# Norm outputs of a two-layer hybrid decoder transposed by DMA within SBUF

## The chip, the cores and the metric

One Trainium2 chip, eight cores. Each core runs the same program on its own share of the batch: one prompt of 2048 tokens and 16 sample sequences of 4 tokens, 2112 tokens in 17 tiles (16 of 128 rows, the last of 64). Nothing passes between cores. The metric is the device time of the slowest core, in microseconds (us).

## The reference, cut to what matters

Two layers, each a mixer and an MLP, each followed by a layer norm over 1024 features. Layer 0 mixes by gated linear attention, layer 1 by a gated short convolution:

```python
def layer_norm(x, g, b):
    mu = jnp.mean(xf, axis=-1, keepdims=True)
    var = jnp.mean(jnp.square(xf - mu), axis=-1, keepdims=True)
    return ((xf - mu) * lax.rsqrt(var + LN_EPS) * g + b).astype(x.dtype)

def mlp(x, w_up, w_down):
    return jnp.square(jax.nn.relu(x @ w_up)) @ w_down

def trunk(x, ...):
    for i in range(DEPTH):
        h, s = gla_mixer(x, ...) if i % N_MIXERS == 0 else conv_mixer(x, ...)
        x = layer_norm(ALPHA * x + h, ln1_g[i], ln1_b[i])
        x = layer_norm(ALPHA * x + mlp(x, mlp_w_up[i], mlp_w_down[i]), ln2_g[i], ln2_b[i])
    return x, ...
```

So there are four norms, called sites 0 to 3: behind the attention, behind the MLP of layer 0, behind the convolution, behind the MLP of layer 1. The outputs of sites 0, 1 and 2 (the inner norms) are inputs of a further matrix product; that of site 3 is the result.

## The kernel before, in words

The residual stream lies in SBUF as rows: `xr`, 17 tiles of 128 tokens by 1024 features, float32. A matrix product needs its input with the features on the partitions. That copy is `xT`: 128 partitions, 8 chunks of 128 features, 2112 tokens, bf16. Each inner norm has to bring its result from `xr` to `xT`.

The work is written out by hand as one program per engine, with semaphores between them (`inc` and `at` give and find their counts; L83 is the helper that waits). An engine, and the DMA queue that it issues, works in the order in which its program is written.

A norm stage goes tile by tile. TensorE: `z_product` (L692) multiplies a tile by a 1024x1024 weight, 16 matmuls of 512 columns into a pair of PSUM banks, three pairs in turn. VectorE: `z_evac` (L1142) adds the result to `xr`, `norm_center` of the tile before (L1151) and `norm_out` of the tile before that (L1159), with the gain and bias rows in `rowA` and `rowB`. ScalarE: `sum_squares` (L1390 to L1396) for the variance. POOL: `casts` (L385) writes the finished tile as bf16 to one of two buffers, `xn[t % 2]`. TensorE: `n_transpose` (L707) turns the tile with 8 transposes into PSUM bank 4 or 7, four tiles behind the product (`LAG`). ScalarE: `xT_out` (L1401) copies the bank to `xT`. The last four tiles of a site are transposed between the first groups of the next product (`pending`).

The product after sites 0 and 2 is the MLP's first: four passes, each `up_product` (L424) over five blocks of 424 tokens (the last 416) by 8 groups of 8 matmuls, then a `z_product` for the 17 tiles. Only the first pass waits for `xT`: at the first group of a block, for the last tile that the block touches (tiles 3, 6, 9, 13, 16). The product after site 1 is the convolution's: 8 weight slices, each over the five blocks by three groups (also L424); its first slice waits in the same way. Site 0 follows the output product of the attention, site 1 the last down pass of the MLP, site 2 the convolution's output product.

SP issues plain loads and stores. After the loads of `xr` (L287), for sites 1 to 3, it waits for the last tile of the site before and loads the next gain and bias rows (L250, L251), then the convolution's state in (L293) or out; last the stores of the result. POOL issues the weight loads (L319) into a ring of four slabs, each when the slab's last user is done; in its program they stand before and behind the casts of a site, not among them.

Of the kernel before, what the change touches and what calls it, by code (L numbers as in the profile page):

```python
# [12 lines left out]
NCH = 8  # L13
# [81 lines left out]
def write_program(nc, first):  # L95
# [24 lines left out]
    with ExitStack() as st:  # L120
# [118 lines left out]
        def sync_program():  # L239
# [33 lines left out]
            for t in range(NT):  # L273
# [12 lines left out]
                src = xp[128 * t:128 * t + 128, :] if t < 16 else xs[:, :]  # L286
                e.dma_start(out=xr[0:rows_of(t), t, :], in_=src).then_inc(*inc("xr%d" % t, by=16))  # L287
            for site in range(1, 4):
                q.wait_ge(*at("x", site - 1, NT - 1))
                rows_load(site)  # L290
                if site == 1:
                    q.wait_ge(*at("xc", 0, 16))
                    e.dma_start(out=scio[0:32, :], in_=scv[:, :]).then_inc(*inc("scin", by=16))  # L293
                if site == 2:
                    q.wait_ge(*at("cso", 1))
                    e.dma_start(out=cs[:, :], in_=scio[0:32, :]).then_inc(*inc("cs", by=16))
                    e.dma_start(out=cp[:, :], in_=scio[32:34, :]).then_inc(*inc("cp", by=16))
# [9 lines left out]
        def pool_program():  # L307
# [69 lines left out]
            def casts(site, first_t, last_t):  # L377
                for t in range(first_t, last_t):
                    r = rows_of(t)
                    q.wait_ge(*at("x", site, t))  # L380
                    if t >= 2:
                        q.wait_ge(*at("n_t", site, t - 2))
                    elif site:
                        q.wait_ge(*at("n_t", site - 1, 15 + t))
                    e.tensor_copy(out=xn[t % 2][0:r, :], in_=xr[0:r, t, :]).then_inc(*inc("xc", site, t))  # L385

            casts(0, 0, NT)
# [17 lines left out]
        def tensor_program():  # L405
# [292 lines left out]
                    also("slab_used", slab, of=("zm", site, qq, t))  # L698
                    also("slab_used", slab + 1, of=("zm", site, qq, t))

            def n_transpose(site, t):
                r = rows_of(t)
                q.wait_ge(*at("xc", site, t))
                b = put_bank((4, 7)[t % 2], "n_t", site, t)
                take(b)
                for c in range(NCH):
                    ins = e.transpose(out=pbb[b][:, c * 128:c * 128 + r], in_=xn[t % 2][0:r, c * 128:(c + 1) * 128], identity=identb[0:r, 0:r])  # L707
                ins.then_inc(*inc("n_t", site, t))
                busy[b] = [at("xT", site, t)]

            wo = lambda t: z_product(0, 0, H, WO, t, [at("ogT", 12 + t // 4)] if t < 16 else [at("ogTs", 3)])
            k = NSTEP
            scores(k - 1)
# [10 lines left out]
            og_transpose(k - 1)  # L724
            for t in range(4, NT):
                wo(t)
                n_transpose(0, t - LAG)
            pending = [(0, t) for t in range(NT - LAG, NT)]

            def up_product(l, qq):  # L730
                site = 2 * l
                for nb, (n0, nn) in enumerate(NB):
                    for m in range(NCH):
                        slab = UP(l, qq) + m // 4
                        b = put_bank((0, 1, 2, 3, 5, 6)[turn["u"] % 6], "up", l, qq, nb, m)
                        turn["u"] += 1
                        q.wait_ge(*at("slab", slab))
                        if qq == 0 and m == 0:
                            q.wait_ge(*at("xT", site, tiles_in(n0, nn)[-1]))
                        take(b)  # L740
                        group(b, nn, slab % NSLOT, m % 4, xT, n0).then_inc(*inc("up", l, qq, nb, m))
                        busy[b] = [at("hq", l, qq, nb, m)]
                        if pending and (m % 2 or nb):
                            n_transpose(*pending.pop(0))
                also("slab_used", UP(l, qq), of=("up", l, qq, 4, 7))
                also("slab_used", UP(l, qq) + 1, of=("up", l, qq, 4, 7))

            def mlp(l):
                site = 2 * l + 1
                for qq in range(4):  # L750
                    up_product(l, qq)
                    for t in range(NT):
                        nb = [i for i, (n0, nn) in enumerate(NB) if n0 <= 128 * t + rows_of(t) - 1 < n0 + nn][0]
                        z_product(site, qq, H, DN(l, qq), t, [at("hq", l, qq, nb, 7)])
                        if qq == 3 and l == 0 and t >= LAG:
                            n_transpose(site, t - LAG)

            mlp(0)
            pending = [(1, t) for t in range(NT - LAG, NT)]
            for m in range(NCH):  # L760
                q.wait_ge(*at("slab", CIN + m))
                for nb, (n0, nn) in enumerate(NB):
                    if m == 0:
                        q.wait_ge(*at("xT", 1, tiles_in(n0, nn)[-1]))
                    for j in range(3):
                        b = put_bank((0, 1, 2, 3, 5, 6)[turn["u"] % 6], "cv", j, m, nb)
                        turn["u"] += 1
                        take(b)
                        group(b, nn, (CIN + m) % NSLOT, j, xT, n0).then_inc(*inc("cv", j, m, nb))
                        busy[b] = [at(("cg", "Uany", "yT")[j], m, nb)]  # L770
                        if pending and j:
                            n_transpose(*pending.pop(0))
                    if m == 0 and nb == 3:
                        q.wait_ge(*at("scin"))
                        for a in range(2):
                            b = (4, 7)[a]
                            take(b)
                            for j in range(4):
                                ins = e.transpose(out=pb[b][:, j * 32:(j + 1) * 32], in_=scio[0:32, (a * 4 + j) * 128:(a * 4 + j + 1) * 128],
                                                  identity=ident[0:32, 0:32])  # L780
                            ins.then_inc(*inc("sc_t", a))
                            busy[b] = [at("Us_head", a)]
                also("slab_used", CIN + m, of=("cv", 2, m, 4))
            for t in range(NT):
                z_product(2, 0, H, CO, t, [at("yT", 7, [i for i, (n0, nn) in enumerate(NB) if n0 <= 128 * t + rows_of(t) - 1 < n0 + nn][0])])
                if t == 1:
                    q.wait_ge(*at("ust", 7))
                    q.wait_ge(*at("tails", 7))
                    for a in range(2):
# [3 lines left out]
                            ins = e.transpose(out=pb[b][0:34, j * 128:(j + 1) * 128], in_=ust[:, a * 4 + j, :], identity=ident[:, :])  # L793
                        ins.then_inc(*inc("cs_t", a))
                        busy[b] = [at("cso", a)]
                if t >= LAG:
                    n_transpose(2, t - LAG)
            pending = [(2, t) for t in range(NT - LAG, NT)]
            mlp(1)


# [361 lines left out]
        def scalar_program():  # L1163
# [161 lines left out]
                sum_squares(q, 0, t)  # L1325
            for t in range(4, NT):
                sum_squares(q, 0, t)
                xT_out(q, 0, t - LAG)

            def mlp(l, pending):  # L1330
                site = 2 * l + 1
                j = 0
                for qq in range(4):
                    for nb, (n0, nn) in enumerate(NB):
                        for m in range(NCH):
                            q.wait_ge(*at("up", l, qq, nb, m))
                            if j >= 4:
                                q.wait_ge(*at("hq_j", l, j - 4))
                            e.activation(out=sqt[j % 4][:, 0:nn], in_=pb[bank_of("up", l, qq, nb, m)][:, 0:nn], func=AF.Square).then_inc(*inc("sqr", l, j))  # L1339
                            j += 1  # L1340
                            if pending and (m % 2 or nb):
                                xT_out(q, *pending.pop(0))
                    if qq == 3:
                        for t in range(NT):
                            sum_squares(q, site, t)
                            if l == 0 and t >= LAG:
                                xT_out(q, site, t - LAG)

            mlp(0, [(0, t) for t in range(NT - LAG, NT)])
            pending = [(1, t) for t in range(NT - LAG, NT)]  # L1350
            for m in range(NCH):
                for nb, (n0, nn) in enumerate(NB):
                    i = 5 * m + nb
# [2 lines left out]
                    if i >= 2:  # L1356
                        q.wait_ge(*at("Uany", (i - 2) // 5, (i - 2) % 5))
                    e.activation(out=cgs[i % 2][:, 0:nn], in_=pb[bank_of("cv", 0, m, nb)][:, 0:nn], func=AF.Copy).then_inc(*inc("cg", m, nb))
                    if pending:
                        xT_out(q, *pending.pop(0))  # L1360
                    if pending:
                        xT_out(q, *pending.pop(0))
                    q.wait_ge(*at("Uany", m, nb))
                    if i >= 2:
                        q.wait_ge(*at("yT", (i - 2) // 5, (i - 2) % 5))
# [4 lines left out]
                    ins.then_inc(*inc("acc0", m, nb))  # L1370
            for t in range(NT):
                sum_squares(q, 2, t)
                if t >= LAG:
                    xT_out(q, 2, t - LAG)
            mlp(1, [(2, t) for t in range(NT - LAG, NT)])

        def sum_squares(q, site, t):
            e, r = q.e, rows_of(t)
# [15 lines left out]
            e.activation(out=s_[:, 3:4], in_=s_[:, 2:3], func=AF.Ln, scale=1.0 / D, bias=prm[0:r, P_LN:P_LN + 1]).then_inc(*inc("lnv", site, t))  # L1394
            q.wait_ge(*at("lnv", site, t))
            e.activation(out=s_[:, 4:5], in_=s_[:, 3:4], func=AF.Exp, scale=-0.5).then_inc(*inc("rstd", site, t))  # L1396

        def xT_out(q, site, t):
            e, r = q.e, rows_of(t)
            q.wait_ge(*at("n_t", site, t))  # L1400
            e.activation(out=xT[:, :, 128 * t:128 * t + r], in_=pbb[bank_of("n_t", site, t)].rearrange("p (c n) -> p c n", c=NCH)[:, :, 0:r],  # L1401
                         func=AF.Copy).then_inc(*inc("xT", site, t))

        sync_program()
        pool_program()
# [84 lines left out]
```

## Time and profile before

| | |
|---|---|
| time, median of 3 runs | 1637.5 us |
| lowest and highest run | 1635.17 us, 1842.87 us |
| the profiled execution | 1636.49 us |
| its span (slowest core, 3) | 1635.4 us |
| spans of the eight cores | 1627.9 to 1635.4 us |
| TensorE (PE) busy | 1563.8 us, 96% |
| VectorE (DVE) busy | 867.8 us, 53% |
| ScalarE (ACT) busy | 574.3 us, 35% |
| GpSimd (POOL) busy | 187.2 us, 11% |

One execution is profiled, on its slowest core; all times in its views count from the start of that core's span. PE is TensorE's matmuls, PEld its weight loads, SPq an engine's issuing of DMAs. "Busy" leaves out waiting, register and DMA-issuing instructions. The chain is followed back from the last instruction, at each step to what released it.

### The profile page before, as it was taken

How to read it: one execution, taken by the hardware profiler on the slowest of the kernel's cores; microseconds unless marked ns; L12 is line 12 of the kernel's file. 1: busy time of each engine (PE TensorE's matmuls, PEld its weight loads, DVE VectorE, ACT ScalarE, POOL GpSimd, SP SyncE). 2: the span in 40 equal slices, each digit the busy share in tenths (PEclk: the TensorE clock that was granted, in tenths of full speed). 3: DMA queues.
4: the chain of work that ended last, by engine and by line, in shares of the span. 5: the costliest groups of instructions: out<-in, count | busy, mean ns of one | idle time of the engine just before them, and what ended most of it. 6: DMA issues, size and time to landing. Idle time of an engine off the chain costs nothing.

```text
span 1635.4 us, 24979 instructions; the slowest of 8 cores (1627.9 to 1635.4 us)
## 1 busy us (share of the span) xinstructions
PE 1563.8 (96%) x8736; PEld 817.3 (50%) x8736; DVE 867.8 (53%) x1293; ACT 574.3 (35%) x1302; POOL 187.2 (11%) x217
## 2 busy tenths in 40 slices
PE   3899999986999999999999999999999999999997
PEld 1345555553554454454555555555554554544543
DVE  1236677665943343343349856569733433433469
ACT  1255665643741030130136622236620220310344
POOL 3341111001210000000012311002200000000000
PEclk9899999998999999999999999999999999999998
DMA  8834442366043113303303444330411330330214
GB/s 119 96 60 102 81 111 76 80 150 189 1 81 53 21 32 53 52 1 53 52 8 32 64 41 40 52 56 1 78 25 29 52 52 1 52 53 4 48 56 158
DMA packets 105519, 96.56 MB, mean 59 GB/s; under 512 B 37426, under 2 KB 97714, under 8 KB 105396
## 3 DMA queue, kind: packets, MB, share of 16 engines
q0 software_dynamic: 80528, 54.88, 24.8%
q1 hardware_dynamic: 24868, 40.08, 7.6%
q8 instruction: 73, 1.20, 0.3%
q14 instruction: 50, 0.41, 0.1%
HBM read 132.11 MB, written 17.70 MB: 92 GB/s over the span
## 4 chain that ended last, share of the span: by engine, by line
PE 89%; DMA 3%; DVE 3%; issue 2%; ACT 2%; POOL 1%; DVEq 0%; ACTq 0%; SPq 0%; POOLq 0%
PE pb L424 42%; PE pb L692 33%; PE pb L528 4%; PE pb L473 3%; DMA xin_s<-xp 3%; PE pb L707 1%; PE pb L635 1%; ACT sqo_s L1392 1%; DVE xr_s L1142 1%; PE pb L454 1%; DVE S_s L948 1%; PE pb L644 1%; PE pb L588 1%; PE pb L586 1%; DVE H_s L873 1%
## 5 line engine op out<-in xcount | busy, mean ns | idle before, releaser
L424 PE MATMUL pb<-xT_s,ring_s 128*128 128x424 bf16 (+2 forms) x3776 | 692.5, 344 | 0.0
L692 PE MATMUL pb<-ring_s,H_s 128*128 128x512 bf16 (+1 forms) x2720 | 600.1, 381 | 3.7 <-DVE ogp_s L980 2.9
L424 PEld LDWEIGHTS pb<-xT_s,ring_s 128*128 128x128 bf16 x3776 | 368.0, 98 | 307.4 <-issue 3.1
L692 PEld LDWEIGHTS pb<-ring_s,H_s 128*128 128x128 bf16 (+1 forms) x2720 | 266.7, 99 | 317.7 <-issue 12.5
L1339 ACT ACTIVATE sqt_s<-pb 128x424 f32<-128x424 f32 (+1 forms) x320 | 167.1, 523 | 634.1 <-PE pb L424 631.3
L1142 DVE SCALAR_TENSOR_TENSOR xr_s<-xr_s,pb 128x1024 f32<-128x1024 f32 (+1 forms) x170 | 207.4, 1220 | 255.7 <-PE pb L692 255.4
L1056 DVE SCALAR_TENSOR_TENSOR H_s<-pb,sqt_s 128x424 bf16<-128x424 f32 (+1 forms) x320 | 190.6, 597 | 258.1 <-ACT sqt_s L1339 257.8
L1151 DVE SCALAR_TENSOR_TENSOR xr_s<-xr_s,sm_s,rowA_s 128x1024 f32<-128x1024 f32 (+1 forms) x68 | 87.0, 1281 | 8.2 <-DMA rowB_s<-rows 8.2
L1159 DVE SCALAR_TENSOR_TENSOR xr_s<-xr_s,sm_s,rowB_s 128x1024 f32<-128x1024 f32 (+1 forms) x68 | 89.8, 1325 | 0.0
L1392 ACT ACTIVATE sqo_s<-xr_s,sm_s 128x1024 bf16<-128x1024 f32 (+1 forms) x68 | 78.1, 1148 | 6.4 <-ACT sm_s L1390 0.2
L385 POOL CAST xn_s<-xr_s 128x1024 bf16<-128x1024 f32 (+1 forms) x51 | 58.9, 1158 | 180.3 <-DVE xr_s L1159 166.4
L473 PE MATMUL pb<-ring_s,xT_s 128*128 128x512 bf16 x256 | 62.9, 403 | 2.5 <-DVE glT_s L818 2.1
L528 PE MATMUL pb<-ring_s,xT_s 128*128 128x256 bf16 x512 | 63.9, 280 | 0.0
L528 PEld LDWEIGHTS pb<-ring_s,xT_s 128*128 128x128 bf16 x512 | 48.9, 100 | 18.6 <-issue 11.3
L319 POOL DMA_DIRECT2D ring_s<-mlp_w_up x16 | 14.0, 880 | 382.6 <-PE pb L424 358.4
L319 POOL DMA_DIRECT2D ring_s<-mlp_w_down x16 | 14.0, 877 | 342.8 <-PE pb L692 342.8
L1401 ACT ACTIVATE xT_s<-pb 128x1024 bf16<-128x1024 bf16 (+1 forms) x51 | 50.3, 986 | 2.3 <-PE pb L707 1.8
L1366 ACT ACTIVATE acc_s<-U_s,prm_s 128x424 f32<-128x424 f32 (+1 forms) x40 | 25.4, 636 | 70.1 <-DVE U_s L1080 55.7
L848 DVE TENSOR_TENSOR rg_s<-stmp_s,rowA_s 128x512 bf16<-128x512 f32 x17 | 14.5, 850 | 62.9 <-ACT stmp_s L1220 62.9
L1390 ACT ACTIVATE sm_s<-sm_s 128x1 f32<-128x1 f32 (+1 forms) x68 | 13.8, 203 | 96.0 <-DVE xr_s L1142 95.9
L1095 DVE SCALAR_TENSOR_TENSOR acc_s<-U_s,prm_s,acc_s 128x424 f32<-128x424 f32 (+1 forms) x40 | 25.8, 645 | 40.4 <-ACT acc_s L1366 30.9
L707 PE MATMUL pb<-identb_s,xn_s 128*128 128x128 bf16 (+1 forms) x408 | 30.9, 219 | 13.4 <-POOL xn_s L385 12.4
(143 smaller groups left out, 997.7 us busy)
## 6 DMA issues: line engine op xcount, KB each, us to landing
ring_s<-mlp_w_up POOLq DMA_DIRECT2D x16, 1024.0 KB, 12.0
ring_s<-mlp_w_down POOLq DMA_DIRECT2D x16, 1024.0 KB, 13.0
S_s<-sg SPq DMA_DIRECT2D x32, 256.0 KB, 2.8
gs<-S_s SPq DMA_DIRECT2D x32, 256.0 KB, 2.3
xr_s<-xp SPq DMA_DIRECT2D x16, 512.0 KB, 10.1
yp<-xr_s SPq DMA_DIRECT2D x16, 512.0 KB, 2.7
ring_s<-conv_w_in POOLq DMA_DIRECT2D x24, 256.0 KB, 6.8
xin_s<-xp POOLq DMA_DIRECT2D x16, 256.0 KB, 7.8
```

What stands on the lines that cost most here:

```text
L385: e.tensor_copy(out=xn[t % 2][0:r, :], in_=xr[0:r, t, :]).then_inc(*inc("xc", site, t))
L424: ins = e.matmul(pb[b][:, 0:n], lhsT=ring[:, slot, c, m * 128:(m + 1) * 128], rhs=src[:, c, n0:n0 + n], start=(c == 0), stop=(c == NCH - 1))
L473: ins = e.matmul(pb[b][:, :], lhsT=src[:, c, n0:n0 + 128], rhs=ring[:, (R + a) % NSLOT, c, :], start=(c == 0), stop=(c == NCH - 1))
L528: ins = e.matmul(pb[b][:, 256 * i:256 * i + 256], lhsT=lhsT, rhs=ring[:, (QKV + h) % NSLOT, c, 256:512], start=(c == 0 and i == 0), stop=( ...
L692: ins = e.matmul(pb[p[a]][0:r, :], lhsT=src[:, c, 128 * t:128 * t + r], rhs=ring[:, (slab + a) % NSLOT, c, :], start=(c == 0), stop=(c == ...
L1056: e.scalar_tensor_tensor(out=H[:, m, n0:n0 + nn], in0=pb[bank_of("up", l, qq, nb, m)][:, 0:nn], scalar=0.0, in1=sqt[j % 4][:, 0:nn], op0=A ...
L1142: e.scalar_tensor_tensor(out=z, in0=z, scalar=ALPHA if qq == 0 else 1.0, in1=p[0:r, :], op0=ALU.mult, op1=ALU.add, **kw).then_inc(*inc("z" ...
L1151: q.e.scalar_tensor_tensor(out=xr[0:r, t, :], in0=xr[0:r, t, :], scalar=sm[0:r, t % 8, 1:2], in1=rowA[0:r, :], op0=ALU.add, op1=ALU.mult). ...
L1159: q.e.scalar_tensor_tensor(out=xr[0:r, t, :], in0=xr[0:r, t, :], scalar=sm[0:r, t % 8, 4:5], in1=rowB[0:r, :], op0=ALU.mult, op1=ALU.add). ...
L1339: e.activation(out=sqt[j % 4][:, 0:nn], in_=pb[bank_of("up", l, qq, nb, m)][:, 0:nn], func=AF.Square).then_inc(*inc("sqr", l, j))
L1392: e.activation(out=sqo[0:r, :], in_=xr[0:r, t, :], func=AF.Square, bias=s_[:, 1:2], accum_out=s_[:, 2:3]).then_inc(*inc("sumsq", site, t))
L1401: e.activation(out=xT[:, :, 128 * t:128 * t + r], in_=pbb[bank_of("n_t", site, t)].rearrange("p (c n) -> p c n", c=NCH)[:, :, 0:r], func=A ...
```

## The change

For the three inner norms the eight 128x128 blocks of a cast tile go from `xn` straight to `xT` by DMAs that transpose, issued by SP. TensorE's `n_transpose` and ScalarE's `xT_out` are gone from every place where they were called, with the lag and the pending tiles. POOL's cast of tile t waits for the transfers of tile t - 2 instead of TensorE's transposes. A tile's `xT` event is the arrival of its eighth block; the two buffers count on two semaphores. In SP's program the transposes of a site stand ahead of the load of the next rows. The rest is unchanged.

```diff
             for site in range(1, 4):
+                for t in range(NT):
+                    r = rows_of(t)
+                    q.wait_ge(*at("xc", site - 1, t))
+                    for c in range(NCH):
+                        e.dma_start_transpose(out=xT[:, c, 128 * t:128 * t + r], in_=xn[t % 2][0:r, 128 * c:128 * c + 128]
+                                              ).then_inc(*inc("xTd%d" % (t % 2), site - 1, t, c, by=16))
+                    also("xT", site - 1, t, of=("xTd%d" % (t % 2), site - 1, t, 7))
                 q.wait_ge(*at("x", site - 1, NT - 1))
                 rows_load(site)
...
                     if t >= 2:
-                        q.wait_ge(*at("n_t", site, t - 2))
+                        q.wait_ge(*at("xT", site, t - 2))
                     elif site:
-                        q.wait_ge(*at("n_t", site - 1, 15 + t))
+                        q.wait_ge(*at("xT", site - 1, 15 + t))
                     e.tensor_copy(out=xn[t % 2][0:r, :], in_=xr[0:r, t, :]).then_inc(*inc("xc", site, t))
...
-            def n_transpose(site, t):
-                r = rows_of(t)
-                q.wait_ge(*at("xc", site, t))
-                b = put_bank((4, 7)[t % 2], "n_t", site, t)
-                take(b)
-                for c in range(NCH):
-                    ins = e.transpose(out=pbb[b][:, c * 128:c * 128 + r], in_=xn[t % 2][0:r, c * 128:(c + 1) * 128], identity=identb[0:r, 0:r])
-                ins.then_inc(*inc("n_t", site, t))
-                busy[b] = [at("xT", site, t)]
...
             for t in range(4, NT):
                 wo(t)
-                n_transpose(0, t - LAG)
-            pending = [(0, t) for t in range(NT - LAG, NT)]
...
-                        if pending and (m % 2 or nb):
-                            n_transpose(*pending.pop(0))
...
-                        if qq == 3 and l == 0 and t >= LAG:
-                            n_transpose(site, t - LAG)
...
-                if t >= LAG:
-                    n_transpose(2, t - LAG)
-            pending = [(2, t) for t in range(NT - LAG, NT)]
...
-        def xT_out(q, site, t):
-            e, r = q.e, rows_of(t)
-            q.wait_ge(*at("n_t", site, t))
-            e.activation(out=xT[:, :, 128 * t:128 * t + r], in_=pbb[bank_of("n_t", site, t)].rearrange("p (c n) -> p c n", c=NCH)[:, :, 0:r],
-                         func=AF.Copy).then_inc(*inc("xT", site, t))
```

## Rows read from the trace of the kernel before

**Rows 1.** Busy us (share of the span) xinstructions, whole span, page
```profile
PE 1563.8 (96%) x8736; PEld 817.3 (50%) x8736; DVE 867.8 (53%) x1293; ACT 574.3 (35%) x1302; POOL 187.2 (11%) x217
```

**Rows 2.** The chain that ended last, shares of the span by line
```profile
PE pb L424 42%; PE pb L692 33%; PE pb L528 4%; PE pb L473 3%; DMA xin_s<-xp 3%; PE pb L707 1%; PE pb L635 1%; ACT sqo_s L1392 1%; DVE xr_s L1142 1%; PE pb L454 1%; DVE S_s L948 1%; PE pb L644 1%; PE pb L588 1%; PE pb L586 1%; DVE H_s L873 1%
```

**Rows 3.** Groups: line, engine, operation, tiles xcount | busy us, mean ns | idle before, releaser
```profile
L385 POOL CAST xn_s<-xr_s 128x1024 bf16<-128x1024 f32 (+1 forms) x51 | 58.9, 1158 | 180.3 <-DVE xr_s L1159 166.4
...
L1401 ACT ACTIVATE xT_s<-pb 128x1024 bf16<-128x1024 bf16 (+1 forms) x51 | 50.3, 986 | 2.3 <-PE pb L707 1.8
...
L707 PE MATMUL pb<-identb_s,xn_s 128*128 128x128 bf16 (+1 forms) x408 | 30.9, 219 | 13.4 <-POOL xn_s L385 12.4
```

**Rows 4.** The chain in order of time, sites 0 and 2: start us, us, what
```profile
396.24 5.74 PE pb L692 x16
401.98 0.45 PE pb L707 x8
402.42 3.45 PE pb L692 x16
...
458.69 45.76 PE pb L424 x256
...
1171.11 45.76 PE pb L424 x256
```

**Rows 5.** Timeline, site 0, TensorE and VectorE: start, us, operation [idle before <-releaser]
```profile
395.23 1.01 PE L707 MATMUL pb<-identb_s,xn_s 128*128 128x128 bf16 x8 [12.35 <-POOL xn_s L385]
...
402.16 1.22 DVE L1142 SCALAR_TENSOR_TENSOR xr_s<-xr_s,pb 128x1024 f32<-128x1024 f32 x1 [2.58 <-PE pb L692]
...
409.96 1.22 DVE L1142 SCALAR_TENSOR_TENSOR xr_s<-xr_s,pb 128x1024 f32<-128x1024 f32 x1 [0.28 <-PE pb L692]
```

**Rows 6.** SP's waits: releaser, us in total, times, longest
```profile
SPq L83 <- DVE xr_s L1159: 1055.8, 20, 469.5
```

**Rows 7.** Timeline of SP's issues, at the start and around site 0
```profile
3.38 0.43 SPq L247 DMA_DIRECT2D mseq_s<-cst  x1
...
382.92 5.19 SPq L287 DMA_DIRECT2D xr_s<-xp  x8
...
453.62 0.43 SPq L251 DMA_DIRECT2D rowB_s<-rows  x1
```

**Rows 8.** DMA issues: tiles, engine xcount, KB each, median us to landing
```profile
ring_s<-mlp_w_down POOLq DMA_DIRECT2D x16, 1024.0 KB, 13.0
...
gs<-S_s SPq DMA_DIRECT2D x32, 256.0 KB, 2.3
...
ring_s<-conv_w_in POOLq DMA_DIRECT2D x24, 256.0 KB, 6.8
...
gp<-S_s SPq DMA_DIRECT2D x4, 128.0 KB, 1.7
```

**Rows 9.** Timeline, the first cast of each site
```profile
393.02 1.95 POOL L385 CAST xn_s<-xr_s 128x1024 bf16<-128x1024 f32 x1 [35.87 <-DVE xr_s L1159]
...
866.95 1.04 POOL L385 CAST xn_s<-xr_s 128x1024 bf16<-128x1024 f32 x1 [8.56 <-DVE xr_s L1159]
...
1107.58 1.04 POOL L385 CAST xn_s<-xr_s 128x1024 bf16<-128x1024 f32 x1 [13.04 <-DVE xr_s L1159]
```

**Rows 10.** Timeline, site 1: TensorE from block 4 of the conv product on
```profile
938.02 52.25 PE L424 MATMUL pb<-xT_s,ring_s 128*128 128x416 bf16 x292
```

**Rows 11.** Busy us of the engines by stretch, then granted clock, DMA share, GB/s
```profile
396.00:402.00 6.00, 6.00 (x23) 2.33 (x21) 3.58 (x5) 2.85 (x6) 2.08 (x2) 0.61 0.78 278
402.00:440.00 38.00, 38.00 (x237) 19.59 (x235) 35.36 (x40) 27.01 (x57) 9.36 (x9) 1.00 0.00 1
```

**Rows 12.** Timeline: POOL's loads behind the casts, VectorE's first use of rowA
```profile
455.00 1.75 POOL L319 DMA_DIRECT2D ring_s<-mlp_w_down  x2
...
926.78 5.26 POOL L319 DMA_DIRECT2D ring_s<-conv_w_in  x6
...
860.83 1.28 DVE L1151 SCALAR_TENSOR_TENSOR xr_s<-xr_s,sm_s,rowA_s 128x1024 f32<-128x1024 f32 x1
```

More of the change, by code:

```diff
@@ L754, in mlp @@
                         z_product(site, qq, H, DN(l, qq), t, [at("hq", l, qq, nb, 7)])
-                        if qq == 3 and l == 0 and t >= LAG:
-                            n_transpose(site, t - LAG)
             mlp(0)
-            pending = [(1, t) for t in range(NT - LAG, NT)]
             for m in range(NCH):
@@ L770, in tensor_program @@
                         busy[b] = [at(("cg", "Uany", "yT")[j], m, nb)]
-                        if pending and j:
-                            n_transpose(*pending.pop(0))
                     if m == 0 and nb == 3:
@@ L1327, in scalar_program, with mlp @@
                 sum_squares(q, 0, t)
-                xT_out(q, 0, t - LAG)
-            def mlp(l, pending):
+            def mlp(l):
                 site = 2 * l + 1
@@ L1340, in mlp @@
                             j += 1
-                            if pending and (m % 2 or nb):
-                                xT_out(q, *pending.pop(0))
                     if qq == 3:
@@ L1345, in mlp @@
                             sum_squares(q, site, t)
[L1346 to L1350, printed above, removed]
+            mlp(0)
             for m in range(NCH):
@@ L1358, in scalar_program @@
                     e.activation(out=cgs[i % 2][:, 0:nn], in_=pb[bank_of("cv", 0, m, nb)][:, 0:nn], func=AF.Copy).then_inc(*inc("cg", m, nb))
[L1359 to L1362, printed above, removed]
                     q.wait_ge(*at("Uany", m, nb))
@@ L1372, in scalar_program @@
                 sum_squares(q, 2, t)
-                if t >= LAG:
-                    xT_out(q, 2, t - LAG)
-            mlp(1, [(2, t) for t in range(NT - LAG, NT)])
+            mlp(1)
         def sum_squares(q, site, t):
```

## The prediction

> **What bounds the kernel now.** I read the busy shares first: TensorE is busy for 96% of the 1635.4 us span, the next engine for 53% [rows 1]. The chain that ended last says the same by line: 42% and 33% lie on the two big products (L424, L692), and the transposes that the change removes (L707) are 1% of it [rows 2]. Then the groups by line, for what is to go: 408 matmuls at L707 and 51 copies at L1401, and the 51 casts that stay [rows 3]. TensorE sat idle 13.4 us ahead of L707, nearly all of it once.
>
> Next the stage itself, in the chain of site 0 (the merge behind the attention): one tile is 3.45 us of product and 0.45 us of transposes, TensorE without a gap, so the period is 3.90 us [rows 4]. The timeline of VectorE shows that it is only just behind: it is idle 0.28 us per tile, waiting for the product [rows 5]. So without transposes on TensorE the period can fall by 0.28 us only, not by 0.45.
>
> Last, who takes the work over: SP has nothing else to do in these stretches; 1055.8 us of its waiting is for finished norms [rows 6]. What it will need per transfer is the open price, and it decides the forecast.
>
> **What goes, if nothing else grew.** Per site about 12 tiles at 0.28 us, 3.4 us, and four transposes of 0.45 us among the first groups of the next product, 1.8 us: 5.2 us. At site 0 TensorE also waits 12.35 us for the first cast; that wait goes, but VectorE then sets the pace and gains only its 2.58 us idle at 402.16 [rows 5]. Sum 3 x 5.2 + 2.6 = 18.2 us, 1.1% of the time. The 51 copies of ScalarE go at no gain: ScalarE is busy 35% of the span [rows 1].
>
> **What comes.** Each tile now costs eight transfers, issued by SP one after the other, each 128x128 bf16, 32 KB: 51 x 8 = 408. Tile t is complete when its eighth has landed. POOL's cast of tile t+2 waits for that (two xn buffers), and the next product waits for a tile's xT by blocks of 424 columns: tiles 3, 6, 9, 13 and 16.
>
> The trace has no such transfer. Its price is bounded from below by what SP takes to issue a plain one: 0.43 us for 2 KB as for 512 KB, 0.65 us each in a run of eight loads (5.19 us) [rows 7]. That would hold if transfers overlap freely. From above I take each as a whole landing: a transfer out of SBUF on the same queue lands 1.7 us after its issue for 128 KB and 2.3 us for 256 KB [rows 8]. So eight cost between 3.4 and 18.4 us. The nearest row is the 128 KB one, four times as large. The line through both rows, 0.6 us per 128 KB, gives 1.7 - 0.6 x 96/128 = 1.25 us for 32 KB. I take this estimate, and that the queue finishes one transposing transfer before the next: 10.0 us per tile, against a stage period of 3.9. Nothing lowers it below the issue price; a loss above 2.3 us each I see no reason for.
>
> The Trainium skill weighs against the change at this point: its page VectorE: DVE Perf Modes (The three transpose paths) puts one 128x128 bf16 transpose by the DMA crossbar at 1309 ns. By that figure a tile takes 10.5 us and the estimate below would be 1912.6 us. No run here shows it yet.
>
> The transfers then form one chain per site, from the end of its first cast: 395.0, 868.0 and 1108.6 us [rows 9]. Seventeen tiles take 170 us. Against that stands the moment at which TensorE needs tile 16 today:
> - Site 0: the first up product has 40 groups; the last 32 start at 458.69 and take 45.76 us, 1.43 each [rows 4], so block 4 (group 32) starts at 458.69 + 24 x 1.43 = 493.0. Tile 16 lands at 395.0 + 170.0 = 565.0: 72.0 us late.
> - Site 1: the conv product uses a block in only three groups, so it runs through the blocks faster and needs tile 16 at 938.0 [rows 10]. It lands at 1038.0: 100.0 us late.
> - Site 2: like site 0, 1171.11 + 24 x 1.43 = 1205.4 [rows 4]; lands at 1278.6: 73.2 us late.
> Together 245.2 us. The waits at the earlier blocks lie inside these, since the last landing sets the end. The 18.2 us of gains vanish here: what TensorE saves ahead of a wait it only waits longer.
>
> After each wait TensorE starts at a lower clock. The trace has one such place: idle 12.35 us [rows 5], then a mean granted clock of 0.61 over 396 to 402 us, against 1.00 after it (half speed is the 1.2 GHz level) [rows 11], and the 16 matmuls took 5.74 instead of 3.45 us [rows 4]. That is 2.3 us, three times 6.9 us.
>
> What I cost at nothing, with its cover:
> - POOL's weight loads stand in its queue behind the casts. The last cast of site 0 waits for tile 14, so it ends at 395.0 + 150.0 + 1.0 = 546.0; two loads (1.75 us to issue [rows 12], 13.0 us to land [rows 8]) are there at 561, and the down product wants them at about 565.0 + 2.3 + 11.4 = 578.7. Some 18 us cover; without it every us is paid. At site 1 the first two conv slabs are loaded ahead of the casts; the next two follow the last cast, 868.0 + 151.0 = 1019.0, take 5.3 us to issue [rows 12] and 6.8 us to land [rows 8], and are there at 1031, ahead of tile 16.
> - SP's own loads of the next norm's rows move behind the transposes, from 453 us to about 565 us [rows 7]; they are wanted at 860.8 [rows 12]. The other two sites keep over 50 us as well.
> - Nothing is late next on ScalarE: its sum of squares doesn't wait for xT.
>
> The sum is made against the profiled execution: 1636.5 us, of which 1635.4 is the span and 1.1 lies around it; the median of the runs is 1637.5. 1636.5 + 245.2 + 6.9 = 1888.6 us, 15% slower. One us more or less per tile moves it by 3 x 17 = 51 us.
>
> **The rivals.**
> - *The transfers stream at issue pace (not slower).* SP hands out a plain transfer every 0.43 us, so a tile takes 3.4 us, under the period of 3.6 that VectorE leaves, and all 18.2 us are gained: 1618 us, within 2%. Its place is SP's queue, its condition a price per transfer. Site 1 pays first, from (938.0 - 868.0)/(17 x 8) = 0.51 us; sites 0 and 2 from 0.72 and 0.71. At the 0.65 us of the loads the sum is 88.4 - 70.0 + 2.3 - 13.0, about 8 us slower; past about 0.74 us each, 2% is passed. For it: the queue and the DMA engines are empty (DMA share 0.00 from 402 to 440 us [rows 11]). Against it: the smallest transfer out of SBUF lands only 1.7 us after its issue [rows 8], so at issue pace four must be under way at once, in a kind of which the trace shows none. The Trainium skill has a rule on this side: Advanced Engine Details and Errata (X-Bar Transpose (TRN2)) calls transposing transfers as fast as ordinary ones; by it this rival would hold. No run here shows it yet. Chance 0.11.
> - *Each transfer costs a full landing of 2.3 us.* Then 18.4 us per tile, 312.8 per site: 214.8 + 242.8 + 216.0 + 6.9 = 680.5, 2317 us. For it: no row of the trace moves data across partitions, so plain rows may flatter it. Against it: that row moves 256 KB, eight times as much. Chance 0.12 for 1.6 us each and more.
> - *The clock stays low.* While the product waits for tiles, TensorE works 11.4 us in every 33. If it stays at the lower level through the last block, that block takes twice as long: 11.4 us at sites 0 and 2, 4.3 at site 1, 27.1 in place of 6.9: 1909 us. Against it: after the one idle stretch here it was back at 1.00 within 6 us [rows 11]. Chance 0.07.
>
> **How the numbers follow.** The forecast (0.75 to 1.6 us per transfer) has 0.70, the rivals 0.11, 0.12 and 0.07. The range leaves out the streaming rival and the greater part of the landing rival, 0.2 in all: 1790 us (8.1 us per tile) to 2050 us (13.2 us per tile). A measurement of this kernel can tell about 2% from no change. Slower by more than that holds for the forecast, the clock, the landing: 0.89. Within 2% is the streaming rival: 0.10. Faster by over 2% would need more than the 18.2 us that there are: 0.01.
>
> **What would show it.** Right: on TensorE L707 is gone and the period of a norm stage is near 3.6 us; SP issues eight transfers back to back, some 10 us per tile; the first product after each site waits at blocks for transfers, longest in the conv product, and the waits sum to about 245 us; the remaining stages keep their lengths. Wrong: SP's eight take under 5 us (the price), or TensorE waits for weights behind POOL's casts rather than for xT (the cover), or norm stages lengthen before their product starts.

## The result, and the profile after

The changed kernel takes 1912.96 us (median of 4 runs) against 1637.02 us; the ratio is 1.1694 with a 95% interval of 1.1677 to 1.171. The medians include one slow run of each kernel (1842.87 and 1988.79 us; in the latter the cores of one die had a clock of 0.88 instead of 0.92), and the ratio and its interval leave these out. The profiled execution takes 1913.8 us, its span on the slowest core, 6, is 1912.8 us. Lines have moved: L424 is now L431, L692 is L699, L1142 is L1127, L385 is L392; L707 and L1401 are gone, and L293 is the transposing transfer.

Of the page of the changed kernel, first the busy time by engine, as in [rows 1], then the chain's shares by line, as in [rows 2]:

```profile
PE 1570.9 (82%) x8328; PEld 802.0 (42%) x8328; DVE 866.7 (45%) x1293; ACT 528.7 (28%) x1251; POOL 185.2 (10%) x217
...
PE pb L431 31%; SPq L293 27%; PE pb L699 21%; PE pb L535 3%; PE pb L480 2%; DMA xin_s<-xp 2%; PE pb L642 1%; ACT sqo_s L1365 1%; DVE xr_s L1127 1%; PE pb L461 1%; DVE S_s L933 1%; PE pb L651 1%; PE pb L595 0%; PE pb L593 0%; DVE H_s L858 0%
```

TensorE's busy time has hardly changed, but its share fell from 96% to 82%. Two changes nearly cancel in it: the 30.9 us of transposes [rows 3] are gone, and the matmuls of L431 are busy for 722.6 us, where those of L424 were for 692.5, as they now run at a lower clock between the waits (see below). 27% of the chain is now SP's queue at L293, a line that the kernel before did not have.

The new line by itself: instructions (least, median, largest ns), who waits for it, and from issue to landing:

```profile
L293 SPq DMA_TRANSPOSE xT_s<-xn_s x408: 1088/1233/3300, 392.8 to 1477.7; - x136
...
  POOL xn_s L392: 423.3, 46
  PE pb L431: 275.3, 14
DMA to landing us min/median/max: 2.2/2.3/11.2
```

The 275.3 us for which TensorE waited are nearly the whole difference: the two profiled executions lie 277.3 us apart. Each transfer holds SP for 1.23 us, and lands 2.3 us after its issue. The end of site 1 in the chain shows both: SP starts the next transfer 1.27 us after the one before, and the last one needs 2.37 us to land, its own hold included:

```profile
1124.21 1.23 SPq L293
1125.44 0.04 issue
1125.48 2.37 DMA xT_s<-xn_s
```

SP's timeline gives the three chains, as eight transfers per tile without a break:

```profile
392.84 178.62 SPq L293 DMA_TRANSPOSE xT_s<-xn_s  x136
571.56 0.53 SPq L250 DMA_DIRECT2D rowA_s<-rows  x1
...
950.14 176.56 SPq L293 DMA_TRANSPOSE xT_s<-xn_s  x136
...
1301.59 177.33 SPq L293 DMA_TRANSPOSE xT_s<-xn_s  x136
```

And TensorE's timeline shows who pays: at site 0 each block of 64 matmuls waits for its last tile, at site 1 each block of 24 from the second on (the last row runs on into the following slice), at site 2 again the last of the five:

```profile
437.96 13.11 PE L431 MATMUL pb<-xT_s,ring_s 128*128 128x424 bf16 x64 [5.61 <-DMA xT_s<-xn_s]
468.59 13.15 PE L431 MATMUL pb<-xT_s,ring_s 128*128 128x424 bf16 x64 [17.52 <-DMA xT_s<-xn_s]
500.33 14.33 PE L431 MATMUL pb<-xT_s,ring_s 128*128 128x424 bf16 x64 [18.59 <-DMA xT_s<-xn_s]
541.17 14.39 PE L431 MATMUL pb<-xT_s,ring_s 128*128 128x424 bf16 x64 [26.50 <-DMA xT_s<-xn_s]
572.81 13.72 PE L431 MATMUL pb<-xT_s,ring_s 128*128 128x416 bf16 x64 [17.25 <-DMA xT_s<-xn_s]
...
1023.61 6.65 PE L431 MATMUL pb<-xT_s,ring_s 128*128 128x424 bf16 x24 [25.70 <-DMA xT_s<-xn_s]
1054.30 6.66 PE L431 MATMUL pb<-xT_s,ring_s 128*128 128x424 bf16 x24 [24.04 <-DMA xT_s<-xn_s]
1095.28 6.66 PE L431 MATMUL pb<-xT_s,ring_s 128*128 128x424 bf16 x24 [34.31 <-DMA xT_s<-xn_s]
...
1128.09 12.24 PE L431 MATMUL pb<-xT_s,ring_s 128*128 128x416 bf16 x52 [25.55 <-DMA xT_s<-xn_s]
...
1480.26 13.96 PE L431 MATMUL pb<-xT_s,ring_s 128*128 128x416 bf16 x64 [16.94 <-DMA xT_s<-xn_s]
```

The norm stage itself became shorter. VectorE's timeline at site 0, against [rows 5], has two successive additions of a product 3.53 us apart, with no idle time between, where it was 3.90 us:

```profile
400.83 1.21 DVE L1127 SCALAR_TENSOR_TENSOR xr_s<-xr_s,pb 128x1024 f32<-128x1024 f32 x1
...
404.36 1.21 DVE L1127 SCALAR_TENSOR_TENSOR xr_s<-xr_s,pb 128x1024 f32<-128x1024 f32 x1
```

### The profile page after: what moved, and what is told of

Its sections match the earlier page's. It is cut to its first block, busy times and chain, and to the rows that moved or that the text cites. A ratio compares the mean times of both kernels' runs of the same rounds, so it can differ in the third digit from the quotient of the medians.

```text
span 1912.8 us, 24433 instructions; the slowest of 8 cores (1890.4 to 1912.8 us)
## 1 busy us (share of the span) xinstructions
PE 1570.9 (82%) x8328; PEld 802.0 (42%) x8328; DVE 866.7 (45%) x1293; ACT 528.7 (28%) x1251; POOL 185.2 (10%) x217
## 4 chain that ended last, share of the span: by engine, by line
PE 62%; SPq 27%; DMA 3%; DVE 3%; issue 3%; ACT 2%; POOL 1%; DVEq 0%; ACTq 0%; POOLq 0%
PE pb L431 31%; SPq L293 27%; PE pb L699 21%; PE pb L535 3%; PE pb L480 2%; DMA xin_s<-xp 2%; PE pb L642 1%; ACT sqo_s L1365 1%; DVE xr_s L1127 1%; PE pb L461 1%; DVE S_s L933 1%; PE pb L651 1%; PE pb L595 0%; PE pb L593 0%; DVE H_s L858 0%
## 5 line engine op out<-in xcount | busy, mean ns | idle before, releaser
L431 PE MATMUL pb<-xT_s,ring_s 128*128 128x424 bf16 (+2 forms) x3776 | 722.6, 354 | 276.4 <-DMA xT_s<-xn_s 275.3
L431 PEld LDWEIGHTS pb<-xT_s,ring_s 128*128 128x128 bf16 x3776 | 376.3, 100 | 611.3 <-issue 321.5
L699 PE MATMUL pb<-ring_s,H_s 128*128 128x512 bf16 (+1 forms) x2720 | 594.8, 381 | 9.8 <-DVE xr_s L1127 6.1
L699 PEld LDWEIGHTS pb<-ring_s,H_s 128*128 128x128 bf16 (+1 forms) x2720 | 268.0, 99 | 332.9 <-issue 20.4
L1127 DVE SCALAR_TENSOR_TENSOR xr_s<-xr_s,pb 128x1024 f32<-128x1024 f32 (+1 forms) x170 | 206.9, 1217 | 243.4 <-PE pb L699 243.3
L392 POOL CAST xn_s<-xr_s 128x1024 bf16<-128x1024 f32 (+1 forms) x51 | 56.5, 1109 | 483.1 <-DMA xT_s<-xn_s 423.3
L1065 DVE TENSOR_TENSOR U_s<-pb,cgs_s 128x424 f32<-128x424 f32 (+1 forms) x40 | 23.4, 585 | 130.5 <-PE pb L431 126.7
L1337 ACT ACTIVATE cgs_s<-pb 128x424 f32<-128x424 f32 (+1 forms) x40 | 20.9, 522 | 159.8 <-PE pb L431 159.8
```

What stands on the lines that cost most here:

```text
L431: ins = e.matmul(pb[b][:, 0:n], lhsT=ring[:, slot, c, m * 128:(m + 1) * 128], rhs=src[:, c, n0:n0 + n], start=(c == 0), stop=(c == NCH - 1))
L699: ins = e.matmul(pb[p[a]][0:r, :], lhsT=src[:, c, 128 * t:128 * t + r], rhs=ring[:, (slab + a) % NSLOT, c, :], start=(c == 0), stop=(c == ...
L1127: e.scalar_tensor_tensor(out=z, in0=z, scalar=ALPHA if qq == 0 else 1.0, in1=p[0:r, :], op0=ALU.mult, op1=ALU.add, **kw).then_inc(*inc("z" ...
```

## The experiments

Theory A is that a transposing transfer has a price of its own on SP's queue, paid per transfer. Against it stand B, a price per byte; a price that any small transfer has; and a pace set by landing and buffers.

**One transfer per tile.** The same bytes, an eighth of the transfers:

```diff
-                    for c in range(NCH):
-                        e.dma_start_transpose(out=xT[:, c, 128 * t:128 * t + r], in_=xn[t % 2][0:r, 128 * c:128 * c + 128]
-                                              ).then_inc(*inc("xTd%d" % (t % 2), site - 1, t, c, by=16))
+                    e.dma_start_transpose(out=xT[:, :, 128 * t:128 * t + r], in_=xn[t % 2][0:r, :]
+                                          ).then_inc(*inc("xTd%d" % (t % 2), site - 1, t, by=16))
...
```

> Each tile goes in one transfer of 128x1024 instead of eight of 128x128; the same bytes move, everything else is the change. Theory A (the price is paid per transfer: in the changed kernel SP was held 1.23 us by each, 1.28 from one to the next): one hold of 1.3 us per tile, 51 in all, far under the stage period of 3.53 us; TensorE waits for no transfer, and the whole gain comes: 3 x (12 x 0.37 + 4 x 0.45) + 2.6 = 21 us, about 1616 us (1610 to 1625). Theory B (the price is paid per byte, 32 KB in 1.28 us): one hold of about 10.2 us per tile, and the time stays at 1913 us. In between: a hold of h us per tile up to 3.5 costs nothing.

Measured: 1622.89 us against 1637.7, ratio 0.9904 (0.9868 to 0.994): 15 us faster than the kernel before. The line's own view, with SP's hold and the landing:

```profile
L292 SPq DMA_TRANSPOSE xT_s<-xn_s x51: 1201/1217/6182, 395.1 to 1154.4; - x51
...
  POOL xn_s L391: 14.4, 4
DMA to landing us min/median/max: 3.0/3.1/13.0
```

Eight times the bytes hold SP for 1.22 us, about as long as 32 KB did, and land in 3.1 us instead of 2.3. TensorE is not among those who wait. B falls; A holds. The gain is 6 us short of the 21 expected, and inside the range given.

**Two transfers per block**, each of 64 rows:

```diff
                     for c in range(NCH):
-                        e.dma_start_transpose(out=xT[:, c, 128 * t:128 * t + r], in_=xn[t % 2][0:r, 128 * c:128 * c + 128]
+                        for p in range(0, r, 64):
+                            e.dma_start_transpose(out=xT[:, c, 128 * t + p:128 * t + p + 64], in_=xn[t % 2][p:p + 64, 128 * c:128 * c + 128]
...
```

> Each block goes in two transfers of 64 rows (16 KB): twice the transfers, the same bytes. Theory A (price per transfer): 264 transfers per site at 1.28 us, 337 us; tile 16 late by 241, 269 and 243 us, and 7 us of low clock: about 2397 us. Theory B (price per byte): 1913 us as in the changed kernel, SP held about 0.64 us by each.

Measured, in one run: 2400.87 us, 4 us from A's sum. The hold is the same with half the bytes:

```profile
L294 SPq DMA_TRANSPOSE xT_s<-xn_s x792: 1088/1229/2367, 395.5 to 1965.5; - x198
```

**Plain transfers of the same blocks.**

```diff
-                        e.dma_start_transpose(out=xT[:, c, 128 * t:128 * t + r], in_=xn[t % 2][0:r, 128 * c:128 * c + 128]
+                        e.dma_start(out=xT[0:r, c, 128 * t:128 * t + r], in_=xn[t % 2][0:r, 128 * c:128 * c + r]
...
```

In the last tile, of 64 rows, a block is 64x64 here.

> The same 408 transfers of the same blocks between the same tiles, but plain: the blocks arrive as they are, so xT holds untransposed blocks (the transposition is left out). If the price lies in the transposing kind: SP issues a plain one every 0.43 us, 3.4 us per tile, under the period, and the time is the streaming rival's, about 1616 us (under 1640). If any small transfer between two places of SBUF holds the queue so long, it stays near 1913 us.

Measured: 1675.52 us, ratio 1.0216 (1.0157 to 1.0274), between the two expectations:

```profile
L293 SPq DMA_DIRECT2D xT_s<-xn_s x408: 461/601/1893, 394.1 to 1236.3; - x136
```

About half of the hold belongs to the transposing kind, since the plain one holds SP for 0.60 us; of the 276 us lost, 38 are left. But the expectation was too low: in a run of many the pace was not 0.43 us but 92 us / 136 = 0.68, near the price of the eight loads in [rows 7] and not that of the single ones. At 5.4 us per tile site 1 is late even with plain transfers: 34 of the 41 us for which TensorE waits for them are there.

**Two blocks per transfer**, four of 128x256 per tile:

```diff
-                    for c in range(NCH):
-                        e.dma_start_transpose(out=xT[:, c, 128 * t:128 * t + r], in_=xn[t % 2][0:r, 128 * c:128 * c + 128]
+                    for c in range(0, NCH, 2):
+                        e.dma_start_transpose(out=xT[:, c:c + 2, 128 * t:128 * t + r], in_=xn[t % 2][0:r, 128 * c:128 * c + 256]
...
```

> Four transfers per tile, each of two blocks (128x256): half the transfers, the same bytes. Theory A (price per transfer, 1.28 us): 5.1 us per tile, 87 us per site. Sites 0 and 2 are covered by the 46 us until block 4. Site 1, from a first cast at 861.5 (868.0 less what site 0 gains): tile 16 lands at 861.5 + 86.9 + 2.3 = 950.7, where the kernel without transposes starts block 4 at 927.3: 23 us late, 2 us of low clock, on top of its 1621 us: about 1647 us (1635 to 1660), no faster than before although the queue has half the work. Theory B (per byte): 1913 us.

Measured: 1666.08 us, ratio 1.0186 (1.0164 to 1.0209). A's price stands (a hold of 1.25 us), and half the transfers bring back 247 of the 276 us. The time missed A's estimate by 19 us and lies outside its range. The chain at the end of site 0 and of site 1, and POOL's timeline, show where:

```profile
480.58 1.25 SPq L293
481.87 7.04 DMA xT_s<-xn_s
...
954.99 1.57 SPq L293
956.56 0.04 issue
956.60 6.79 DMA xT_s<-xn_s
```

```profile
474.09 1.75 POOL L326 DMA_DIRECT2D ring_s<-mlp_w_down  x2
...
949.88 5.26 POOL L326 DMA_DIRECT2D ring_s<-conv_w_in  x6
```

The last transfer of these sites lands after 7 us instead of 2.4. POOL's weight loads, held back by the casts, start as the last tiles' transfers are on their way. That the loads delay them fits the trace of the changed kernel: there the loads go out at 552.81 us, and the transfers issued from 551 to 564 us land after 5.9 us (median), those from 402 to 545 and from 565 to 572 us after 2.3. Among the plain transfers the last of site 1 needed 10.9 us, where the median was 1.8. That moving the loads would bring the time back was not tried.

**No transposes at all.** The loop on SP is gone, xT keeps its older content, and a tile counts as ready with its cast:

```diff
...
-                        e.dma_start_transpose(out=xT[:, c, 128 * t:128 * t + r], in_=xn[t % 2][0:r, 128 * c:128 * c + 128]
...
                     e.tensor_copy(out=xn[t % 2][0:r, :], in_=xr[0:r, t, :]).then_inc(*inc("xc", site, t))
+                    also("xT", site, t, of=("xc", site, t))
```

> Leaves the transposes of the three inner norms out altogether: xT keeps its older content, and a tile counts as ready once it is cast. It is the ceiling of what taking them off TensorE and ScalarE can give. From the changed kernel's norm stage (period 3.53 us, set by VectorE, against 3.90 before) and the four transposes at the head of each next product: 21 us, about 1616 us. If TensorE's share in the chain (51 x 0.45 = 23 us and the wait of 12 us) came back in full, it would be about 1602 us.

Measured: 1621.09 us against 1637.7, ratio 0.9889 (0.9847 to 0.9931): the ceiling is 17 us, nearer to the 21 than to the 35 of TensorE's full share. TensorE, in this kernel's timeline, waits for VectorE at the head of the next product:

```profile
448.75 3.69 PE L425 MATMUL pb<-xT_s,ring_s 128*128 128x424 bf16 x10 [5.09 <-DVE H_s L1035]
```

The 4 us short of 21 stay open. The version with one transfer per tile is within 2 us of this ceiling.

**Site 1 back on TensorE**, sites 0 and 2 as in the change. Against the kernel before:

```diff
+BY_DMA = (0, 2)
...
+                for t in range(NT) if site - 1 in BY_DMA else ():
...
             def n_transpose(site, t):
+                if site in BY_DMA:
+                    return
...
         def xT_out(q, site, t):
+            if site in BY_DMA:
+                return
```

> The change at sites 0 and 2 alone; site 1 has its transposes on TensorE again. By the sum of the forecast each site pays for itself: site 1 is the dearest because its next product reaches block 4 after 20 us instead of 46. Its price in the changed kernel's trace is the waits of the conv product, 25.7 + 24.0 + 34.3 + 25.6 = 109.6 us, of which some 2 us of run and the norm stage's gain stand against each other: about 1806 us (1797 to 1815). If the sites paid alike, a third of 276 us would go: 1821 us.

Measured: 1802.56 us, ratio 1.1022 (1.1004 to 1.1039). Site 1 alone cost 110 us, 40% of the loss with a third of the transfers; the sites do not pay alike.

**Three buffers for the cast tiles**, with three semaphores for their transfers:

```diff
...
-                    if t >= 2:
-                        q.wait_ge(*at("xT", site, t - 2))
+                    if t >= 3:
+                        q.wait_ge(*at("xT", site, t - 3))
...
-                    e.tensor_copy(out=xn[t % 2][0:r, :], in_=xr[0:r, t, :]).then_inc(*inc("xc", site, t))
+                    e.tensor_copy(out=xn[t % 3][0:r, :], in_=xr[0:r, t, :]).then_inc(*inc("xc", site, t))
```

> Three xn buffers instead of two, so that the cast of a tile waits for the transfers of three tiles before. Theory A (SP's queue is held without a break, the turn of the buffers is hidden): 1913 us as with two, at most 5 us per site less (178.6 us of the first site against 136 x 1.28 = 173.7). Rival (the cast's wait for a landing and the landing itself set the pace): the pace per tile falls by the cast's 1.04 us and a landing of 2.3 us, 3 x 17 x up to 3.3, and the time goes towards 1750 us.

Measured: 1911.93 us, ratio 1.1689 (1.1668 to 1.171): nothing. The rival by which the cast's turn sets the pace falls.

## Why the prediction was right, and which step of it missed

The forecast was 1888.6 us, the median is 1912.96: 276 us slower instead of 252. By its steps:

- *SP's queue sets the end, through one chain per site.* Right. 275.3 us of waiting for these transfers are the loss (the sign named was about 245), SP works through 136 transfers per site without a break, and with the bytes unchanged the number of transposing transfers moves the time: 51, 204, 408 and 792 of them give 1623, 1666, 1913 and 2401 us.
- *1.25 us per transfer.* The size was nearly right, the reason was wrong. I read it off a line through two landing times, as if a transfer had to land before the next starts, and a small one landed sooner. But one follows the other after 1.23 us of hold and 0.04 of issue while it needs 2.3 us to land, so two are under way; and from 16 to 256 KB the hold hardly changes (medians on one core, 4, in four runs: 1.229, 1.232, 1.247 and 1.232 us). It is a price per transfer, paid on SP's queue, and not one of bytes or of landing; what SP does in that time no run shows. That the extrapolation came to 1.25 is chance: for one transfer per tile the same line gives 2.3 us.
- *The sum.* From the first transfer to the first matmul of block 4 it takes 180.0, 178.0 and 178.7 us (572.81 - 392.84 and so on), where the forecast had 170.0 each: 26.6 us more. Two small terms remain: the first chain starts at 392.84 us instead of 395.0, and the low clock costs 7.7 us instead of 6.9, so 1888.6 + 26.6 - 2.2 + 0.8 = 1913.8, the profiled execution. The mis-sized term is the pace, 532.5 us / 408 = 1.305 us on average, gaps and slow holds included, instead of 1.25 (22.5 us), and the landing of the last (4.1 us).
- *Site 1 is the dearest, sites 0 and 2 are partly covered.* Right, 110 us shown by undoing it.
- *The clock.* Right in size: the last block's 64 matmuls take 13.72 and 13.96 us where 64 of [rows 4] take 11.4, so 2.3 and 2.5 us; at site 1 the 52 of the last row take 12.24 us where 52 of [rows 4] take 9.3, so 2.9 us. Over 393 to 572 us the mean granted clock was 0.76 against 0.985 over the whole span of the kernel before. The low clock of the earlier blocks costs nothing, as it falls into waits: of the 30 us that L431 is busy longer, 7.7 reach the time.
- *The gains vanish.* Right: the period fell to 3.53 us, and TensorE then waited for the first block already (at site 1 for the second). Their size, 18.2 us, was near the 17 us of the ceiling, in part by luck: the period fell by 0.37 us and not by 0.28, and with 0.37 the same sum gives 21.
- *POOL's weight loads are covered.* Right for the changed kernel: no wait for a slab at L699. What I did not see is the other direction, transfers that land late while the loads are under way, which costs time where the chain is short.

The streaming rival fell: not even plain transfers of these blocks keep the issue pace of 0.43 us that its bound rests on. Its sum of 8 us for 0.65 us each was too low as well: at 0.68 us they lost 38, partly as their last transfers landed late. The landing rival had the landing right, 2.3 us, but landings overlap. The clock that stays low did not come: behind the last wait of site 1 the granted clock is 0.50 over 1128 to 1132 us and 1.00 over 1136 to 1140.

Of the Trainium skill, VectorE: DVE Perf Modes (The three transpose paths) gives 1309 ns for one 128x128 bf16 transpose, which came out nearer than my line: 1912.6 us by it, 1912.96 measured. The trace agrees for a transfer of that size (1.27 us to the next, 1.305 on average); that the time agrees to 0.4 us is partly luck, as the small terms of the sum cancel. The runs add that it is no price per block, since a transfer of eight blocks is held as briefly. The Trainium skill's rule in Advanced Engine Details and Errata (X-Bar Transpose (TRN2)), by which transposing transfers are as fast as ordinary ones, does not hold here: for a block of 32 KB the hold is 1.23 against 0.60 us and the landing 2.3 against 1.8, and 256 KB land in 3.1 us, against 2.3 for a plain store of that size [rows 8]. The Trainium skill's page DMA: Bandwidth & Descriptors (Rules for kernel authors) asks to coalesce small transfers into large ones; one per tile is that, and it turned 17% slower into 1% faster.

## What to carry to other kernels

Where work moves from an engine to a DMA queue, count the instructions that the queue's engine issues, times the hold of one, and set that against the time until the consumer reaches the last tile. Before giving up, make each transfer as large as the access pattern allows: here 17 per site instead of 136 made the slower kernel the fastest of the three. And look for the engine just behind the one that is relieved: of 35 us taken off TensorE's path, 17 came back, since VectorE, idle for only 0.28 us per tile [rows 5], then set the pace.

## What the runs showed of the hardware that was not expected

The hold of a transposing transfer differs by core: the median is 1.233 or 1.232 us on cores 0, 2, 4 and 6, and 1.202 us on 1, 3, 5 and 7; the spans follow, 1907 to 1913 against 1890 to 1897 us. Plain transfers of the same blocks show it too (0.601 against 0.586 us), so it is no trait of transposing. The cause stays open.

Where one transfer per tile lets the casts run late at site 0, VectorE's last norm operation takes 2.05 us instead of 1.27, three times, each when POOL's cast starts just ahead of it. Why is not shown. VectorE and POOL in this kernel's timeline:

```profile
412.07 1.27 DVE L1135 SCALAR_TENSOR_TENSOR xr_s<-xr_s,sm_s,rowA_s 128x1024 f32<-128x1024 f32 x1
413.27 2.05 DVE L1143 SCALAR_TENSOR_TENSOR xr_s<-xr_s,sm_s,rowB_s 128x1024 f32<-128x1024 f32 x1
```

```profile
413.18 1.06 POOL L391 CAST xn_s<-xr_s 128x1024 bf16<-128x1024 f32 x1 [1.27 <-DMA xT_s<-xn_s]
```
